# A third stage in chunks of 64 tokens: all its products on quadrants of TensorE, five inverse levels, a compact state, and semaphores cleared by ranges

## The chip, the cores and the metric

The program runs on all eight cores of one Trainium2 chip. Each core finishes two of the sixteen prompt tiles and one of the eight sample sequences, and carries the recurrence up to them itself, so there are no transfers between cores. The metric is the device time in microseconds of the slowest core. Before the change it was 1784.64 us, the median of three runs (1783.02 to 1789.71).

## The reference

The program is one inference step of a two-layer encoder for a prompt of 2048 rows and a sample batch of 8 sequences of 16 rows, 1024 channels wide. The first layer mixes tokens with the RWKV-7 recurrence over 16 heads of 64 channels:

```python
def step(S, inp):
    r_t, w_t, k_t, v_t, kk_t, a_t = inp
    sa = jnp.einsum('bhvk,bhk->bhv', S, -kk_t)
    S = (S * w_t[:, :, None, :] + sa[..., None] * (kk_t * a_t)[:, :, None, :]
         + v_t[..., None] * k_t[:, :, None, :])
    return S, jnp.einsum('bhvk,bhk->bhv', S, r_t)
```

The second layer is windowed attention over keys and values of the mixed rows. A core's prompt rows are put at the end of a stream of 2048 rows (zeros ahead where there are fewer), and it carries the state through all 16 tiles of 128 tokens; outputs are needed of the last three alone.

## The kernel before

The kernel is a row of stages, each a block in which every engine has a program written out by hand; semaphores order the engines, and between two stages `clear_semaphores` sets all of a stage's semaphores to zero. The stages on a core are A1 (projections, decays and the factors of the recurrence for all tiles, written to memory), A2 (values and gates of the tiles whose output this core makes), A3 (the recurrence itself), then the output of the first layer, the attention, and the second output.

**A2** takes four tiles of 128 rows (`TILES = T + 1 - PRE`): three of the prompt and one of the sample, which has 16 rows. A tile is 96 matmuls of 128x128 weights by 512 columns, in the order value, gate, value, gate (two halves of 512 channels each): per block of 128 channels one in float32 of the high part, one of the low part (lines 789, 790), and one in bfloat16 (line 791). In the first tile the products wait for the pieces of the weights, which VectorE and ScalarE cut into parts.

**A3** (`phase_a3`) takes one tile `t` of 128 tokens per step, `T` = 16 steps; `PRE` = 13 tiles only carry the state, the last three (`full`) also give outputs. In a step stand, for each of the 16 heads:

- `level` (lines 1396 to 1427): the inverse of a triangular 128x128 matrix by doubling blocks, `LEVELS` = 2, 4, 8, 16, 32, 64. On each level TensorE forms M (line 1412, 16 matmuls of 64 columns), VectorE masks it (1984), TensorE forms T and U (1422, 1424, 32 matmuls of 64 columns) and ScalarE copies them back (1738). Weights are 128x128 in float16. The heads go in two groups `g` of eight.
- `correct` (1429 to 1456): a residual (1439, 1440) and a correction (1455), four rounds of four heads, and among them the part `x` of the chain for this tile.
- `chain`: what needs the state: `x` (1460, 1467), `sa` (1508), `p` (1528), and in full tiles `rs` (1485) and `o`. They are float32, and each matmul stands in the trace as two instructions. `x`, `sa`, `o` have the 128 tokens as rows of the array and a half of its columns (form 128*64).
- `scores` of the next tile (1382, form 64*128, eight evictions of 512 columns by VectorE at 1944), `turn` (1393), and `values` (1542): the value projection of tile `t`, 48 matmuls 128x512, for which A1 left no room.

`plan` lays these units into the gaps between the level's products: `FILLS` = 4 slots in each of the 6 levels, 24 slots; `fill(g)` stands behind M of group `g`, `fill(2 + g)` behind its T. The values lie in slots 8 to 23, three matmuls in each; the chain of the tile before lies in slots 1, 2 (`sa`) and 5, 6 (`p`), scores in 3, 7, 11, 15.

The state `st` is 128x128 per pair of heads, of which the two diagonal 64x64 blocks are used; VectorE updates it once per step (2022, 2030). GpSimd subtracts the identity (1868) and forms the low part of the matrix (1876), four times each per tile. The order in every queue is that of the code; no scheduler moves anything.

Of the kernel before, what the change touches and what calls it, by code (L numbers as in the profile page):

```python
# [75 lines left out]
class Masks:  # L76


    NAMES = ["ident", "incl", "neg_lower", "strict", "s_incl", "s_neg_lower", "s_strict",
             "lev1", "lev2", "lev4", "lev8", "lev16", "lev32", "lev64", "lev1T"]  # L80

    def __init__(self, nc, ctx):
        self.all = ctx.enter_context(nc.sbuf_tensor("masks", [P, len(self.NAMES), P], F32))

        self.extra = {}

    def __getitem__(self, name):
        return self.extra[name] if name in self.extra else self.all[:, self.NAMES.index(name), :]

    def pair(self, name):  # L90

        at = self.NAMES.index(name)
        return self.all[:, at:at + 2, :]
# [33 lines left out]
def build_cum_masks(nc, m, pool, order):  # L127
# [9 lines left out]
    link(nc.gpsimd.tensor_scalar(m["cum_incl"][0:64, :], m["cum_incl"][0:64, :], -1.0, 0.0, ALU.add, ALU.add))  # L137
# [3 lines left out]
def build_tile_masks(nc, m, tools):  # L141

    link, keep = tools.link, tools.keep
    for sample in ("", "s_"):
        for name in ("incl", "strict", "neg_lower"):
            link(nc.gpsimd.memset(m[sample + name], -1.0 if name == "neg_lower" else 1.0))
            if sample:
                keep_sequences(keep, m[sample + name])
        keep(m[sample + "incl"], ALU.is_ge, 0, -1, LINE)
        keep(m[sample + "strict"], ALU.is_gt, 0, -1, LINE)  # L150
        keep(m[sample + "neg_lower"], ALU.is_gt, 0, 1, [[-1, P]])


def build_level_masks(nc, m, tools):
# [3 lines left out]
    for b in (1, 2, 4, 8, 16, 32, 64):  # L158
        v = m[f"lev{b}"].rearrange("p (g h i) -> p g h i", h=2, i=b)
# [5 lines left out]
        link(nc.gpsimd.tensor_tensor(m[f"lev{b}"], m[f"lev{b}"], m["ident"], ALU.subtract))  # L165
# [5 lines left out]
    link(nc.gpsimd.tensor_tensor(m["lev1T"], m["lev1T"], m["ident"], ALU.subtract))  # L171

# [7 lines left out]
def clear_semaphores(nc, sems):  # L180

    block = nc.Block()
    with block:

        @block.gpsimd
        def _(pool):
            for s in sems[0::4]:
                pool.sem_clear(s)

        @block.scalar  # L190
        def _(act):
            for s in sems[1::4]:
                act.sem_clear(s)

        @block.vector
        def _(dve):
# [866 lines left out]

# [2442 lines left out]
```

## Time and profile before

| | |
|---|---|
| median of three runs | 1784.64 us |
| the profiled execution, its own time | 1788.81 us |
| its span, core 7 (cores 0 to 7: 1764.6 to 1787.1) | 1787.1 us |
| stage A1, with the clearing after it | 0 to 505 |
| A2 | 505 to 621 |
| A3: before the first level, 16 steps, tail | 621 to 648, to 1328, to 1379 |
| first output, attention, second output | 1379 to 1787 |

How to read it: a profile shows the slowest core of one execution, so the sum in the prediction is made against 1788.81 and moved to the median at the end. A matmul's duration in the trace is its latency; matmuls overlap, so what one costs in a row of many is the distance between starts. A form such as 64*64 is the part of the array that holds the weights, rows by columns; the figure behind it is partitions by moving columns.

### The profile page before, as it was taken

Reading aid. Unit: us, or ns where it says so; the run is one execution under the profiler, and the core shown is the slowest. Engines: PE = TensorE matmul, PEld = TensorE weight load, DVE = VectorE, ACT = ScalarE, POOL = GpSimd, SP = SyncE. Lnnn points to the kernel's source line nnn. Section 1 sums busy time; section 2 is a strip of 40 time slices with the busy share of each in tenths; the row PEclk is TensorE's granted clock in tenths of the full one; section 3 lists DMA queues with packets and bytes.
Section 4 is the critical chain, followed back from the end, with each engine's and each line's share of the span. In section 5 each row is a group of like instructions: output and inputs, shape, how many; then the busy total and the mean of one; then the engine's idle time right before and its main releaser. Section 6 shows DMA issues by size and latency. Waiting matters only on the chain. (4 is left out here: it accounts for less than half of the span.)

```text
span 1787.1 us, 39439 instructions; the slowest of 8 cores (1764.6 to 1787.1 us)
## 1 busy us (share of the span) xinstructions
PE 1477.1 (83%) x16320; PEld 1064.9 (60%) x16320; DVE 1095.2 (61%) x1987; ACT 773.6 (43%) x1369; POOL 423.2 (24%) x317
## 2 busy tenths in 40 slices
PE   3898998999949769999999999988774699589587
PEld 2566666656525457777777777777663455266344
DVE  4887777877657356666666666666646442245442
ACT  4555566544444134444444544443332322244431
POOL 0212221210116243333333333322320122100011
PEclk7999999999969869999999999999887799689789
DMA  6253343367573232322222223223451810450350
GB/s 162 105 188 127 141 143 131 137 185 249 192 226 135 91 100 80 90 73 73 73 79 80 84 75 95 61 73 96 127 174 56 255 64 20 129 182 15 117 170 26
DMA packets 136682, 208.94 MB, mean 117 GB/s; under 512 B 57948, under 2 KB 61676, under 8 KB 136504
## 3 DMA queue, kind: packets, MB, share of 16 engines
q1 hardware_dynamic: 136504, 206.41, 36.9%
q8 instruction: 131, 2.15, 0.5%
q14 instruction: 47, 0.39, 0.1%
HBM read 146.10 MB, written 60.28 MB: 115 GB/s over the span
## 5 line engine op out<-in xcount | busy, mean ns | idle before, releaser
L1738 ACT CAST a_tu<-a_pm 128x512 f16<-128x512 f32 x192 | 113.3, 590 | 229.7 <-PE a_pu L1424 229.2
L619 POOL TENSOR_TENSOR a_rn<-a_ss,a_minus_half 128x8 f32<-128x8 f32 x34 | 82.8, 2436 | 397.1 <-DVE a_ss L693 397.1
L789 PE MATMUL a_pk<-a_wk,a_mix_high 128*128 128x512 f32 x272 | 149.6, 550 | 22.7 <-DVE a_wk_low L829 19.2
L1944 DVE TENSOR_TENSOR a_sc<-a_psc,masks 128x512 f32<-128x512 f32 x128 | 82.5, 686 | 114.7 <-PE a_psc L1382 96.3
L1868 POOL TENSOR_TENSOR a_sc<-a_sc,masks 128x512 f32<-128x512 f32 x64 | 93.5, 1462 | 240.2 <-DVE a_sc L1944 240.2
L1422 PE MATMUL a_pm<-a_tu,a_mp 128*128 128x64 f16 x1536 | 120.1, 195 | 29.3 <-DVE a_mp L1984 29.3
L1984 DVE TENSOR_TENSOR a_mp<-a_pm,masks 128x512 f16<-128x512 f32 x192 | 124.5, 681 | 24.9 <-PE a_pm L1412 24.7
L1422 PEld LDWEIGHTS a_pm<-a_tu,a_mp 128*128 128x128 f16 x1536 | 101.1, 99 | 58.0 <-DVE a_mp L1984 41.5
L1424 PE MATMUL a_pu<-a_mp,a_tu 128*128 128x64 f16 x1536 | 119.0, 195 | 0.0
L1738 ACT CAST a_tu<-a_pu 128x512 f16<-128x512 f32 x192 | 114.7, 598 | 0.0
L790 PE MATMUL a_pk<-a_wk,a_mix_low 128*128 128x512 f32 x272 | 108.1, 397 | 0.0
L791 PE MATMUL a_pk<-a_wk_low,a_mix_rough 128*128 128x512 bf16 x272 | 106.8, 393 | 0.0
L1424 PEld LDWEIGHTS a_pu<-a_mp,a_tu 128*128 128x128 f16 x1536 | 100.9, 99 | 5.7
L1412 PE MATMUL a_pm<-a_tu,a_na 128*128 128x64 f16 x1536 | 76.4, 196 | 17.6 <-ACT a_tu L1738 14.7
L1412 PEld LDWEIGHTS a_pm<-a_tu,a_na 128*128 128x128 f16 x1536 | 57.9, 99 | 50.3 <-issue 21.7
L549 ACT COPY a_stage<-a_pout 128x512 f32<-128x512 f32 x110 | 62.0, 583 | 45.6 <-PE a_pout L458 44.4
L1382 PE MATMUL a_psc<-a_fac_t,a_fac_a 64*128 64x128 f32 x512 | 60.3, 314 | 21.9 <-DMA a_fac_k<-factors 17.7
L1876 POOL TENSOR_TENSOR a_n_low<-a_sc,a_na 128x512 f16<-128x512 f32 x64 | 74.1, 1187 | 15.6 <-PE a_pm L1440 15.6
L1542 PE MATMUL a_pch<-wv,a_mix_low 128*128 128x512 f32 x208 | 72.0, 427 | 0.0
L789 PEld LDWEIGHTS a_pk<-a_wk,a_mix_high 128*128 128x128 f32 x272 | 54.4, 200 | 27.5 <-issue 19.4
L791 PEld LDWEIGHTS a_pk<-a_wk_low,a_mix_rough 128*128 128x128 bf16 x272 | 26.2, 96 | 74.7 <-issue 74.7
L1542 PE MATMUL a_pch<-wv,a_mix_high 128*128 128x512 f32 x208 | 67.3, 425 | 0.0
(502 smaller groups left out, 4139.7 us busy)
## 6 DMA issues: line engine op xcount, KB each, us to landing
factors<-a_stage SPq DMA_DIRECT2D x110, 256.0 KB, 2.4
a_wr<-in_a_w_in SPq DMA_DIRECT2D x8, 2048.0 KB, 9.2
a_xs<-in_x_tiles SPq DMA_DIRECT2D x21, 516.0 KB, 4.0
tok_b<-a_bh SPq DMA_DIRECT2D x34, 256.0 KB, 2.5
tok_k<-a_kh SPq DMA_DIRECT2D x34, 256.0 KB, 4.2
a_fac_a<-factors SPq DMA_DIRECT2D x16, 512.0 KB, 4.1
a_fac_t<-factors SPq DMA_DIRECT2D x16, 512.0 KB, 4.3
a_fac_k<-factors SPq DMA_DIRECT2D x16, 512.0 KB, 5.4
```

The costliest lines, as they stand in the source:

```text
L619: nc.gpsimd.tensor_tensor(rn[:, :], ss[:, :], minus_half[:, :].to_broadcast([P, HH]), ALU.pow).then_inc(rn_ready, 1)
L789: nc.tensor.matmul(out, high[:, j, :], w_high[:, j, cols], start=(j == 0), stop=False)
L790: nc.tensor.matmul(out, low[:, j, :], w_high[:, j, cols], start=False, stop=False)
L791: last = nc.tensor.matmul(out, rough[:, j, :], w_low[:, j, cols], start=False, stop=(j == n - 1))
L1412: last = nc.tensor.matmul(pm[g][:, i * HD:(i + 1) * HD].rearrange("p (n c) -> p n c", c=b), na[t % 2][:, h, :], half_cols(tu_t[:, h, 1, :] ...
L1422: nc.tensor.matmul(pm[g][:, cols].rearrange("p (n c) -> p n c", c=b), mp[l][:, h, :], half_cols(tu_t[:, h, 0, :], b, 0), start=True, stop= ...
L1424: last = nc.tensor.matmul(pu[g][:, cols].rearrange("p (n c) -> p n c", c=b), tu_t[:, h, 0, :], half_cols(mp[l][:, h, :], b, 1), start=True ...
L1542: last = nc.tensor.matmul(out, left[:, j, :], right[:, j, cols], start=first, stop=final)
L1738: last = nc.scalar.copy(half_cols(tu[t % 2][:, group[g], i, :], b, i), src)
L1868: nc.gpsimd.tensor_tensor(a, a, m["ident"].unsqueeze(1).to_broadcast([P, 4, P]), ALU.subtract).then_inc(nega_ready, 1)
L1944: nc.vector.tensor_tensor(sc[:, 0:2 + t % 2:1 + t % 2, 4 * q + e:4 * q + 4:2, :], psc[e][:, :].rearrange("p (i n c) -> p n i c", i=2, n=2) ...
L1984: nc.vector.tensor_tensor(half_cols(mp[l][:, group[g], :], b, 1), pm[g][:, :].rearrange("p (h n c) -> p h n c", h=HH, c=b), mask, ALU.mult ...
```

## The change

A tile of 128 tokens is now two chunks of 64, chunk `u` on the partitions `side[u]`. Every product of A3 but the values has weights of 64x64 on one quadrant of the array. The inverse is made of each 64x64 block, so there are five levels; M of a group has 16 matmuls (8 heads by 2 chunks) of 32 columns, T and U 32. Residual, correction and turn have 64 columns. The level's outputs lie side by side in one bank `pl[g]` of a group, 256 columns each, and ScalarE and VectorE take 256 columns where they took 512. GpSimd's subtractions and the evictions of scores are half as many.

The state is [128, 8, 64], and it is updated once per chunk. So the chain has two rounds in each tile, one for each chunk in order: x from the state, `solve` (sa), `update` (p), and in full tiles `output`. The part of x that needs no state (`x_values`) is done for both chunks at once.

The values have a bank of their own (`pv`) and start at slot 0: 24 of them over slots 0 to 8 and 24 over 9 to 18, of 20 slots. The first chunk's `x_state` comes at the end of a step. The mixing of the next tile's rows (`mix_rows`) on VectorE comes at level index 2.

```diff
@@ clear_semaphores
-        @block.gpsimd
-        def _(pool):
-            for s in sems[0::4]:
-                pool.sem_clear(s)
...
         @block.scalar
         def _(act):
-            for s in sems[1::4]:
-                act.sem_clear(s)
...
-        @block.tensor
-        def _(pe):
-            for s in sems[3::4]:
-                pe.sem_clear(s)
+            for first, end in zip(starts, ends):
+                act.sem_clear(range(first, end))
@@ phase_a2
-        TILES = T + 1 - PRE
+        TILES = T - PRE
+            def s_product(k):
+
+                pe.wait_ge(s_mix_ready, k + 1)
+                pe.wait_ge(s_rough_ready, k + 1)
+                w, w_low = ((wv, wv_low), (wg, wg_low))[k]
+                for mat, src in ((w.bitcast(F32), s_whole[k]), (w_low, s_rough[k])):
+                    for j in range(NB):
+                        for i in range(GROUPS):
+                            last = nc.tensor.matmul(s_out[k][lanes(i), :], src[:, j, :], mat[:, j, channels_of(i)],
...
             for t in range(TILES):
                 for h in range(2):
                     for k in (V, G):
                         product(t, h, k)
+                        if t == 0 and h == 1:
+                            s_product(k)
@@ phase_a3
-LEVELS = (2, 4, 8, 16, 32, 64)
+LEVELS = (2, 4, 8, 16, 32)
-        SA_SLOTS, P_SLOTS, V_SLOTS = (1, 2), (5, 6), (8, 24)
-        SCORE_SLOTS, FULL_SCORES, TURN_SLOTS = (3, 7, 11, 15), (3, 7, 11, 15), (18, 24)
+        SCORES, TURNS, V_SLOTS = (4, 8), (15, 18), ((0, 9), (9, 19))
+        LINKS = (("sa", 0, 0), ("p", 0, 3), ("x", 1, 6), ("sa", 1, 8), ("p", 1, 11))
+        FULL_LINKS = (("rs", 0, 0), ("sa", 0, 1), ("rs", 1, 3), ("os", 0, 4), ("o", 0, 5), ("p", 0, 7), ("x", 1, 10), ("sa", 1, 12), ("os", 1, 14), ("o", 1, 15), ("p", 1, 17))
+                    for i in range(HH):
+                        for u in range(2):
+                            h, out = g * HH + i, level_out(g, 0)[side[u], i * 32:(i + 1) * 32]
+                            last = nc.tensor.matmul(out.rearrange("p (n c) -> p n c", c=b), na[t % 2][side[u], h, :],
+                                                    half_cols(tu_t[side[u], h, 1, :], b, 1), start=True, stop=True)
+            def x_state(c, u):
+                pe.wait_ge(xv_filled, c + 1)
+                wait(pe, state_ready, 2 * c + u)
...
+                for j in range(NB):
+                    for e in range(2):
+                        last = nc.tensor.matmul(pch[e][side[u], j_cols(j)], fac_a[c % 3][side[e], j, side[u]], st[side[e], j, :], start=False, stop=(j == NB - 1))
+            def solve(c, u):
+                pe.wait_ge(x_ready, c * 4 + 2 * u + 2)
+                pe.wait_ge(cor_ready, c * 2 + 2)
+                for h in range(NH):
+                    last = nc.tensor.matmul(pch[h % 2][side[u], j_cols(h // 2)], ufin[side[u], h, :], xs[side[u], h_cols(h)], start=True, stop=True)
+            def update(c, u):
+                pe.wait_ge(tok_loaded, (c + 1) * 32)
+                pe.wait_ge(sa_ready, c * 4 + 2 * u + 2)
+                wait(pe, state_sum, 2 * c + u)
+                for j in range(NB):
+                    for k, right in ((1, tok_v[c % 2]), (0, sa)):
+                        for e in range(2):
+                            cols = h_cols(2 * j + e)
+                            last = nc.tensor.matmul(pp[side[e], j_cols(j)], tok[side[u], k, cols], right[side[u], cols], start=(k == 1), stop=(k == 0))
```

Buffers follow: `fac_a` has three, `fac_r` and `tok_v` two. In A1 the decays at the ends of chunks are stored from one array (rows 63 and 127). The sample's tile of A2 is replaced by `s_product`: the sample's columns are taken as 32 instead of 128, and the four quarters of the output channels run on four column groups of the array, 64 matmuls for the values and 64 for the gates, with small operations on GpSimd, ScalarE and VectorE for its inputs and gates.

How rows move on TensorE, at three places. First, the seam of two steps of A3 that carry state only. Before, from the last part of x (`a_pch<-a_tok,a_sc`) over the two last corrections (1455) to M of the next step, `sa` in slot 1 and the first T:

```order
L1467 MATMUL a_pch<-a_tok,a_sc 64x64 x4
L1455 MATMUL a_psc<-a_sa,a_tu_7366 128x128 x8
...
L1455 MATMUL a_psc<-a_sa,a_tu_7366 128x128 x8
L1412 MATMUL a_pm<-a_tu_7365,a_na_7363 128x64 x16
L1508 MATMUL a_pch<-a_xs,a_ufin 64x64 x16
L1422 MATMUL a_pm<-a_tu_7365,a_mp_7367 128x64
L1424 MATMUL a_pu<-a_mp_7367,a_tu_7365 128x64
```

Now the products of x with the values are one run of 32 (1533), then both corrections (1515), x of chunk 0 from the state (1543), M of group 0 (1476), `solve` of chunk 0 (1566), values (1607):

```order
L1533 MATMUL a_pch<-a_tok_v,a_sc 64x64 x32
L1515 MATMUL a_psc<-a_res,a_tu_7276 64x64 x32
L1543 MATMUL a_pch<-a_st,a_fac_a 64x64 x16
L1476 MATMUL a_pl<-a_tu_7277,a_na_7275 64x32 x16
L1566 MATMUL a_pch<-a_xs,a_ufin 64x64 x16
L1607 MATMUL a_pv<-wv,a_mix_high 128x512 x3
L1476 MATMUL a_pl<-a_tu_7277,a_na_7275 64x32 x16
L1607 MATMUL a_pv<-wv,a_mix_high 128x512 x3
```

`sa` moved from behind both groups' M to between them, it is of chunk 0 only, and values stand in the slots from the first one on.

Second, the middle of the same step. Before, values stand between M of the two groups and a turn behind:

```order
L1542 MATMUL a_pch<-wv,a_mix_low 128x512 x3
L1412 MATMUL a_pm<-a_tu_7366,a_na_7364 128x64 x8
L1542 MATMUL a_pch<-wv,a_mix_low 128x512 x3
L1412 MATMUL a_pm<-a_tu_7366,a_na_7364 128x64 x8
L1393 MATMUL a_psc<-a_ident,a_na_7363 128x128 x4
```

Now the scores (1446), all on four quadrants, share a slot with values, and a slot has two or three values with quadrant matmuls (1476, 1489) on both sides:

```order
L1607 MATMUL a_pv<-wv_low,a_mix_rough 128x512 x3
L1476 MATMUL a_pl<-a_tu_7276,a_na_7274 64x32 x16
L1446 MATMUL a_psc<-a_fac_t,a_fac_a 64x64 x4
L1446 MATMUL a_psc<-a_fac_a,a_fac_k 64x64 x4
...
L1607 MATMUL a_pv<-wv_low,a_mix_rough 128x512 x2
L1476 MATMUL a_pl<-a_tu_7276,a_na_7274 64x32 x16
L1607 MATMUL a_pv<-wv,a_mix_high 128x512 x3
L1489 MATMUL a_pl<-a_tu_7276,a_mp_7280 64x32 x2
L1489 MATMUL a_pl<-a_mp_7280,a_tu_7276 64x32 x2
```

So each slot has a passage from 64-wide products to 128-wide ones and back, where before level products and values had one form.

Third, A2. Before, the last rows of its fourth tile and the end of the stage:

```order
L789 MATMUL a_pg<-a_wg,a_mix_g_high 128x512
L790 MATMUL a_pg<-a_wg,a_mix_g_low 128x512
L791 MATMUL a_pg<-a_wg_low,a_mix_g_rough 128x512
L843 UNCONDITIONAL_BRANCH
L200 UNCONDITIONAL_BRANCH
```

Now the stage ends one tile sooner, and in tile 0 a packed product stands behind the second value product and one behind the second gate product (names with `s_out`):

```order
L794 MATMUL a_pv<-wv_low,a_mix_v_rough 128x512
L974 MATMUL a_s_outv<-wv,a_s_wholev 32x256 x32
L974 MATMUL a_s_outv<-wv_low,a_s_roughv 32x256 x32
L792 MATMUL a_pg<-a_wg,a_mix_g_high 128x512
...
L794 MATMUL a_pg<-a_wg_low,a_mix_g_rough 128x512
L974 MATMUL a_s_outg<-a_wg,a_s_wholeg 32x256 x32
L974 MATMUL a_s_outg<-a_wg_low,a_s_roughg 32x256 x32
L792 MATMUL a_pv<-wv,a_mix_v_high 128x512
```

What moved is the sample's share: 96 matmuls of 512 columns at the end became two runs of 64 of 256 columns inside the first tile.

## Rows read from the trace of the kernel before

**Rows 1.** First part: busy us, share of the span, instructions.
```profile
PE 1477.1 (83%) x16320; PEld 1064.9 (60%) x16320; DVE 1095.2 (61%) x1987; ACT 773.6 (43%) x1369; POOL 423.2 (24%) x317
```

**Rows 2.** Stretches: length, then busy time (instructions) of engines, clock, DMA share, GB/s.
```profile
505.00:620.80 115.80, 92.25 (x384) 51.79 (x384) 71.05 (x113) 42.75 (x50) 49.65 (x68) 0.91 0.44 149
620.80:648.00 27.20, 10.22 (x80) 8.63 (x81) 12.71 (x18) 7.96 (x7) 7.05 (x5) 0.50 0.53 134
936.60:978.00 41.40, 38.30 (x695) 30.98 (x692) 27.91 (x53) 19.82 (x37) 14.55 (x10) 1.00 0.28 79
1185.00:1225.40 40.40, 30.78 (x633) 28.09 (x630) 25.29 (x45) 16.14 (x32) 10.36 (x8) 0.87 0.39 119
1225.40:1275.30 49.90, 40.17 (x874) 36.38 (x871) 33.33 (x55) 18.20 (x36) 13.24 (x9) 0.97 0.39 102
1275.30:1328.40 53.10, 40.36 (x797) 36.67 (x797) 26.04 (x48) 18.50 (x35) 9.90 (x6) 0.84 0.41 116
1328.40:1378.90 50.50, 28.67 (x466) 24.71 (x465) 33.93 (x56) 15.21 (x29) 9.58 (x5) 0.75 0.36 124
```

**Rows 3.** Timeline of TensorE at a step's start: start, duration, work, xcount, idle.
```profile
937.69 1.15 PE L1508 MATMUL a_pch<-a_xs,a_ufin 128*64 128x64 f32 x32 [0.77 <-DVE a_ufin L1998]
938.78 0.20 PE L1422 MATMUL a_pm<-a_tu,a_mp 128*128 128x64 f16 x1
...
939.24 0.19 PE L1424 MATMUL a_pu<-a_mp,a_tu 128*128 128x64 f16 x1
...
939.36 1.15 PE L1508 MATMUL a_pch<-a_xs,a_ufin 128*64 128x64 f32 x32
940.44 0.20 PE L1422 MATMUL a_pm<-a_tu,a_mp 128*128 128x64 f16 x1
```

**Rows 4.** Waits of TensorE in a steady step, 936.6 to 978: total, times, longest.
```profile
PE a_pm L1422 <- DVE a_mp L1984: 1.3, 1, 1.3
PE a_pm L1412 <- ACT a_tu L1738: 1.1, 2, 0.6
```

**Rows 5.** Runs of one kind of matmul: durations, first and last start, form.
```profile
L1382 PE MATMUL a_psc<-a_fac_t,a_fac_a x8: 272/272/373, 959.5 to 960.1; 64*128 64x128 f32 x8
...
L1614 PE MATMUL a_pm<-a_s_fac,a_s_st x63: 206/206/227, 1329.0 to 1330.8; 64*64 64x16 f32 x63
...
L3111 PE MATMUL b_pq<-b_wg,b_s_xT x64: 379/379/403, 1637.8 to 1641.1; 128*32 128x256 f32 x64
L3111 PE MATMUL b_pq<-b_wg_low,b_s_rough x32: 272/273/273, 1641.3 to 1642.0; 128*32 128x256 bf16 x32
```

**Rows 6.** Weight loads of TensorE by form, 648 to 1395: busy, mean ns.
```profile
L1422 PEld LDWEIGHTS a_pm<-a_tu,a_mp 128*128 128x128 f16 x1536 | 101.1, 99 | 58.0 <-DVE a_mp L1984 41.5 <-issue 7.2
...
L1614 PEld LDWEIGHTS a_pm<-a_s_fac,a_s_st 64*64 64x64 f32 x64 | 2.1, 135 | 0.6 <-issue 0.6
```

**Rows 7.** Weight loads of 32 columns by form, 1637.7 to 1642.2.
```profile
L3111 PEld LDWEIGHTS b_pq<-b_wg,b_s_xT 128*32 128x32 f32 x64 | 2.0, 110 | 1.4 <-issue 0.2
L3111 PEld LDWEIGHTS b_pq<-b_wg_low,b_s_rough 128*32 128x32 bf16 x32 | 0.9, 97 | 0.2
```

**Rows 8.** Stretch of one whole tile of the second stage, columns as in rows 2.
```profile
585.41:607.60 22.19, 22.19 (x97) 12.70 (x96) 7.46 (x8) 2.37 (x5) 6.18 (x4) 1.00 0.19 72
```

**Rows 9.** VectorE's row of mixing in the steady step: busy us, mean ns.
```profile
L1967 DVE SCALAR_TENSOR_TENSOR a_mix<-a_mix,a_mu,a_x_rows 128x128 f32<-128x128 f32 x8 | 2.2, 346 | 0.0
```

**Rows 10.** Waits of TensorE with the longest totals in steps 13 and 15.
```profile
PE a_pm L1422 <- DVE a_mp L1984: 7.0, 3, 3.0
...
PE a_pch L1460 <- DMA a_tok<-tok_v: 3.2, 1, 3.2
```

**Rows 11.** Waits of TensorE in the second stage, 505 to 620.
```profile
PE a_pg L789 <- DVE a_wg_low L829: 4.2, 3, 1.7
```

**Rows 12.** Four score rounds before tile 0: durations, first and last start.
```profile
L1382 PE MATMUL a_psc<-a_fac_t,a_fac_a x32: 417/417/579, 630.8 to 642.5; 64*128 64x128 f32 x32
```

**Rows 13.** Waits of SyncE's queue at the end of the stages.
```profile
SPq L183 <- PEq L183: 15.3, 6, 3.9
```

More of the change, by code:

```diff
@@ L1381, in scores @@
-                            cols = slice((2 * i + n) * P, (2 * i + n + 1) * P)
-                            last = nc.tensor.matmul(psc[e][:, cols], left[half, j, :], right[half, j, :], start=True, stop=True)
+                            for u in range(2):
+                                j, cols = 4 * q + i, slice((2 * i + k) * HD, (2 * i + k + 1) * HD)
+                                last = nc.tensor.matmul(psc[e][side[u], cols], left[side[e], j, side[u]], right[side[e], j, side[u]], start=True, stop=True)
@@ L1532, in values, with link @@
+            def link(c, part, u):
+                {"rs": reads, "sa": solve, "os": output, "o": output_scored, "p": update, "x": x_state}[part](c, u)
             def values(t, h, part, j):
@@ L1543, in values @@
-                if final:
+                last = nc.tensor.matmul(pv[:, :], left[:, j, :], right[:, j, cols], start=(part == 0 and j == 0), stop=(part == 2 and j == NB - 1))
+                if j == NB - 1 and part == 2:
                     last.then_inc(v_filled, 1)
+                elif j == NB - 1 and h == 1:
+                    last.then_inc((high_used, low_used)[part], 1)
             def plan(t):
-                slots = [[] for _ in range(len(LEVELS) * FILLS)]
-                def spread(units, first, end):
-                    for i, unit in enumerate(units):
-                        slots[first + i * (end - first) // len(units)].append(unit)
@@ L1555, in links @@
-                def links(part):
-                    return [(chain, t - 1, part, j) for j in range(TWOS if part == "rs" else NB)]
-                if t > 0 and full(t - 1):
-                    for part, at in (("rs", FULL_RS), ("sa", FULL_SA), ("o", FULL_O), ("p", FULL_P)):
-                        spread(links(part), *at)
-                elif t > 0:
-                    for part, at in (("sa", SA_SLOTS), ("p", P_SLOTS)):
-                        for i, slot in enumerate(at):
-                            slots[slot] += links(part)[4 * i:4 * i + 4]
+                slots = [[] for _ in range(SLOTS)]
@@ L1565, in plan @@
+                c = t - 1
+                if t > 0:
+                    for part, u, slot in FULL_LINKS if full(c) else LINKS:
+                        slots[slot].append((link, c, part, u))
+                score_slots, turn_slots = (FULL_SCORES, FULL_TURNS) if t > 0 and full(c) else (SCORES, TURNS)
                 if t < T - 1:
-                    for q in range(TWOS):
-                        slots[FULL_SCORES[q] if t > 0 and full(t - 1) else SCORE_SLOTS[q]].append((scores, t + 1, q))
-                    spread([(turn, t + 1, q) for q in range(4)], *TURN_SLOTS)
+                    for q in range(2):
+                        slots[score_slots[q]].append((scores, t + 1, q))
+                        slots[turn_slots[q]].append((turn, t + 1, q))
@@ L1793, in take_o, with take, take_x, take_sa @@
-            def take_o(c):
-                act.wait_ge(o_filled, nth(c))
+            def take(dst, u, ready, scale=1.0):
+                for e in range(2):
+                    src = pch[e][side[u], :].rearrange("p (j n) -> p j n", n=HD)
+                    nc.scalar.mul(of_parity(dst[side[u], :], e), src, scale).then_inc(ready, 1)
+            def take_x(c, u):
+                act.wait_ge(x_filled, 2 * c + u + 1)
+                take(xs, u, x_ready)
+            def take_sa(c, u):
+                act.wait_ge(sa_filled, 2 * c + u + 1)
+                wait(act, p_filled, 2 * (c - 1) + u + 1 if c else 0)
+                take(sa, u, sa_ready, -1.0)
```

1119 lines of the change are left out of this document (596 added, 523 removed).

## The prediction, made before the changed kernel ran

> **What bounds the kernel now.** The page comes first: TensorE is busy 1477 of 1787 us, no other engine over two thirds of it [rows 1]. That is an average over stages, so the stretches come next. A steady step of the third stage (one of the twelve whose ends lie 41.4 us apart) has TensorE busy 38.3 of 41.4 us at full clock, VectorE 27.9, ScalarE 19.8, GpSimd 14.6 [rows 2]: TensorE sets it, with little waiting. The steps of tiles 13, 14, 15 and the tail take 40.4, 49.9, 53.1 and 50.5 us, with TensorE busy 30.8, 40.2, 40.4 and 28.7 [rows 2]: there latency counts too. The timeline of a step's start then shows what a product costs in a row of many, and the waits what remains.
>
> **Paces of TensorE.** Sixteen float16 matmuls of 64 columns go from 938.78 to the last at 939.24: 29 ns each. `sa`, 32 float32 instructions on two column halves, starts at 939.36 and the next product at 940.44, 1.08 us; a pair of instructions has 58 ns, which makes 0.93 [rows 3]. So a passage into a narrower form costs 939.36 - 938.78 - 0.46 = 0.12 us and the way back 0.15, together 0.27. On 64*64 quadrants the sample's reads run 63 instructions in 1.8 us, 29 ns each, always two quadrants in turn [rows 5]: 58 ns on one quadrant, and two run side by side. Its moving side is 16 columns only, so the 58 ns are the load of 64 float32 columns.
>
> The changed level products load 64 float16 columns on a quadrant; no row shows that. A 64-column float32 load lasts 135 ns, a 32-column one 110, a 32-column bfloat16 one 97 [rows 6, 7]: 25 ns for 32 float32 columns leaves a fixed part of 85, and 12 for 32 bfloat16 ones. So 64 columns of 16 bits take some 25 ns, and I take 29 ns per pair of quadrants (the lower bound, the pace of all small products here). The upper bound is the 58 ns of float32.
>
> **The steady step, worked out.** Per tile after the change, in us:
> - M 80 pairs 2.3, T and U 160 pairs 4.6 (five levels), before 2.8 and 5.6 (six).
> - Values 48 matmuls: half of 22.2, the whole tile of the second stage [rows 8], 11.1, as before.
> - Passages: values stand in 19 slots, each with 64-wide products on both sides, 19 x 0.27 = 5.1. Before there were ten passages (two `sa`, two `p`, four scores, two x), 2.7, and 1.2 for float32 loads between level products.
> - Scores 128 instructions on four quadrants at 58/4: 1.9. Before, four rounds of some 0.9 (272 ns latency each, sixteen instructions [rows 5]): 3.6.
> - x: 64 instructions for the values on two quadrants and 32 per chunk from the state on two, 1.9 + 1.9 = 3.7; before 3.6.
> - `sa`: 16 matmuls, 32 instructions per chunk, all on the one quadrant of that chunk, 1.87, twice: 3.7. Before 1.9. Here the two chunks don't overlap, since the second needs the state of the first.
> - `p`: 64 instructions per chunk on two quadrants, 1.87, twice: 3.7. Before 1.9.
> - Residual, correction, turn on two quadrants at 29 ns per pair: 0.9 + 0.5 + 0.5. Before 1.8 + 0.9 + 0.9.
>
> Sum 38.0 after, and 38.0 before as well. Before, waits add 1.3 + 1.1 [rows 4] + 0.77 for `sa` [rows 3], 3.2 in all: 41.2 of the 41.4 measured, so the way of counting holds. After, I count 4.4: `solve` of chunk 0 stands right behind x_state and one group's M (0.23 us) and has to wait for ScalarE to take x, 1.1; that of chunk 1 has a slot of values ahead, 0.8; T of the third level stands behind `mix_rows` on VectorE, eight times 346 ns = 2.8 [rows 9], less some 0.9 of cover, 1.9; residual and x 0.6. Together 42.4, or 1.0 longer, in 13 steps **+13 us**. Bounds per step: -2 (the passages cost the 0.1 of a float32 load, or the waits are covered) to +4.
>
> The Trainium skill says the same of the passages in principle: in TensorEngine Tiling (Array Packing), Key Properties, changing the tiling mode drains the engine. The trace has it at 0.27 us for both ways [rows 3].
>
> **Steps 13 to 15 and the tail.** No values, so no passages. Levels, chain, scores and the rest make 21.9 us; in tiles with output come rs 1.9 (128 instructions on four quadrants), os 1.9 (64 on two) and o 7.4 (64 per chunk on one quadrant, 3.7, twice), 33. Step 13 waits 7.0 us for VectorE's masks [rows 10]; these are 256 columns instead of 512 and a level fewer, so I take 9 for all waits: 31 against 40.8. Steps 14 and 15: 33 + 8 = 41 each against 49.6 and 53.2, which also held 3.2 us for a late load of the values [rows 10], now loaded into a second buffer ahead. Together **-30 us**. The tail has no next tile beneath it, and its `output` runs on one quadrant, 3.7 us per chunk in turn with `solve` and `update`: **+8 us**, between 0 and +14. The granted clock here is 0.87, 0.84, 0.75 [rows 2]; if less work lowered it further, 10 us of this go.
>
> **Before tile 0.** Four rounds of scores take from 630.8 to 642.5 [rows 12], 3.5 each; now two. With fewer evictions **-8 us** (the -7 of two rounds, -1 for the rest).
>
> **Second stage.** One tile of 22.2 us goes [rows 8]. In come two packed products: like the attention's, 64 float32 instructions in 3.4 us and 32 of bfloat16 in 0.9 [rows 5], 4.3 each, 8.7. They stand where TensorE waits 4.2 us for weight pieces [rows 11], so 1 or 2 may be hidden; but they also delay what follows if their inputs are late. **-14 us**, -10 to -18.
>
> **Clearing.** SyncE waits 15.3 us in six places for TensorE's clears [rows 13]; one to three range clears remain, some 0.4 us each: **-13 us**, nothing beside it.
>
> The other edits (masks, ends, three `fac_a`) lie on no path: 0. Sum: 13 - 30 + 8 - 8 - 14 - 13 = -44. From 1788.8, the profiled execution's own time, to 1744.8; that execution is 4.2 above the median, so **1741 us**.
>
> **Rivals.**
> - *Slow weight loads.* If a 64-column float16 load on a quadrant paces at the 58 ns of float32, 304 pairs per tile (240 in levels, 64 in residual, correction and turn) cost 29 ns more, 8.7 us per step: 13 steps 113 and, half hidden by waits, 10 more in the last: 1864 us, slower. It decides against the change from some 41 ns per pair. For it: the level's present 29 ns are for 128-wide weights, another path. Against: the bfloat16 load of 32 columns is 13 ns shorter than float32's [rows 7].
>
> The Trainium skill speaks for this rival: TensorE: Matmul & The Clock Gate, Weight-path perf modes, gives fast weight load to 128 weights that are not float32, and TensorEngine Tiling (Array Packing), Restrictions, says that column tiling turns it off; LDWEIGHTS there is columns/1.2 ns, an estimate of 53 ns for 64 columns. The trace agrees for float32 and shows less for bfloat16.
> - *One bank, two row halves.* Both chunks write the same bank from different row halves of the array. If they exclude each other, 64-column products cost twice: residual, correction, turn +1.8, x_values +1.9, 3.7 per step, some +50: 1791 us, no change. Against: the sample's reads alternate quadrants into one bank at 29 ns, but with 16 columns, where exclusion would not show [rows 5]. Level products of 32 columns would still fit into 29 ns.
>
> The Trainium skill has this rule in TensorEngine Tiling (Array Packing), Gotcha 1: different row tiles cannot access one PSUM bank at the same time.
> - *Waits vanish.* Values in every slot cover all latencies but the mixing, and a passage costs less: -3 per step, 1702 us.
>
> **Numbers.** Main case (1720 to 1775) 0.53; waits vanish 0.14; one bank 0.10; slow loads 0.19; 0.04 for others, half slower. A measurement here tells 0.5%, 9 us, from no change: faster is under 1775.7, slower over 1793.6. Faster 0.53 + 0.14 + 0.03 of the bank case and others = 0.70; same 0.08; slower 0.19 + 0.03 = 0.22. The range leaves out slow loads and little else: 1698 to 1812.
>
> **What would show it.** Level pairs 29 ns apart; 19 passages of 0.27; `sa` 1.9 us per chunk; steady steps of 42 to 43 us; steps 13 to 15 at 31, 41, 41; the second stage 14 us shorter; clearing under 1 us. The prediction is wrong if level products stand 50 ns or more apart, or if a chunk's chain (x_state, solve, update, state) is not ready at its slot and a step waits for it.

## The result and the profile after

The changed kernel takes **1920.5 us** (median of four runs, 1914.4 to 1959.5), against 1783.8 before: 1.0748 times the time before, 95% interval 1.0708 to 1.0788. In some executions the cores of one die run at a lower granted clock and take some per cent longer; the ratios, and the medians of the experiments, leave these out, and the changed kernel's median is then 1919.4. Forecast were 1741 us and a gain of 2.4%; it became 7.5% slower, and worse than the worst rival (1864). The profiled execution has a span of 1919.8 us on core 5; the page's first lines:

```profile
span 1919.8 us, 52691 instructions; the slowest of 8 cores (1896.9 to 1919.8 us)
...
PE 1615.8 (84%) x23360; PEld 1160.2 (60%) x23360; DVE 906.3 (47%) x1683; ACT 688.5 (36%) x1339; POOL 334.5 (17%) x273
```

TensorE has 43% more instructions than before and only 139 us more busy time [rows 1]. The stretches with the columns of [rows 2]: second stage, start of the third, the steady steps 2 and 3, steps 13, 14, 15, and the tail:

```profile
497.90:606.40 108.50, 80.48 (x480) 45.51 (x480) 61.64 (x93) 38.05 (x45) 52.37 (x88) 0.88 0.47 152
606.40:629.80 23.40, 5.13 (x160) 4.65 (x161) 8.99 (x19) 5.02 (x6) 6.58 (x4) 0.50 0.53 138
722.90:779.80 56.90, 51.68 (x1119) 39.03 (x1114) 17.67 (x35) 14.77 (x34) 10.00 (x7) 0.73 0.22 58
779.80:828.50 48.70, 43.26 (x1118) 32.35 (x1114) 17.58 (x35) 14.77 (x34) 8.36 (x7) 0.89 0.25 68
1296.60:1340.40 43.80, 37.40 (x1069) 36.92 (x1064) 15.01 (x27) 11.80 (x30) 4.80 (x4) 0.57 0.38 111
1340.40:1401.50 61.10, 49.04 (x1394) 47.89 (x1390) 16.98 (x32) 13.75 (x34) 4.81 (x4) 0.73 0.29 81
1401.50:1463.50 62.00, 56.26 (x1239) 55.12 (x1235) 17.25 (x35) 15.44 (x36) 9.85 (x6) 0.58 0.36 111
1463.50:1527.40 63.90, 45.36 (x699) 40.71 (x696) 31.97 (x51) 19.27 (x36) 10.51 (x6) 0.64 0.23 83
```

What to see here is the column of the clock, the third from the right. A steady step had 1.00 before [rows 2]; now step 2 has 0.73 and takes 56.9 us, step 3 has 0.89 and takes 48.7, with the same work. Over the twelve steps from the end of step 0 it is 0.81, and they take 631.5 us, where they took 496.5 before (12 x 41.4):

```profile
665.10:1296.60 631.50, 571.32 (x13262) 428.88 (x13256) 209.35 (x412) 176.27 (x407) 106.64 (x72) 0.81 0.23 61
```

The balance, after less before, from the ends of the stages and steps: twelve steady steps +135; steps 13 to 15 +3, +12, +9; tail +13; start of the third stage with step 0 -9; second stage -12; clearing -11.5; the first stage +1 and the later ones -7 make the rest of 133. The second stage itself, from its first instruction to its last, takes 107.9 us (498.5 to 606.4) and took 120.2 (499.3 to 619.5); its row in [rows 2] begins 5.7 us into it and can't be set beside the one above.

The new products themselves cost what the prediction said. Rows of single groups on TensorE, as in [rows 5] (1489 is one half of T and U, 1566 `solve`, 1533 x_values, 1446 scores):

```profile
L1489 PE MATMUL a_pl<-a_tu,a_mp x16: 179/179/200, 786.3 to 786.7; 64*64 64x32 f16 x16
...
L1566 PE MATMUL a_pch<-a_xs,a_ufin x32: 218/218/267, 782.1 to 784.0; 64*64 64x64 f32 x32
...
L1533 PE MATMUL a_pch<-a_tok_v,a_sc x64: 218/218/267, 826.1 to 827.9; 64*64 64x64 f32 x64
...
L1446 PE MATMUL a_psc<-a_fac_a,a_fac_k x32: 218/218/218, 791.3 to 792.1; 64*64 64x64 f32 x32
```

T and U of one group are 16 float16 matmuls of this name and 16 of the other, from 786.3 to 786.8: 16 pairs of quadrants in 0.47 us, 29 ns each. `solve` of one chunk: 32 instructions from 782.1 to 784.0, 58 ns each on one quadrant. x_values: 64 instructions from 826.1 to 827.9 on two quadrants in different row halves, which in the code (`pch[e][side[u]...]`) write one bank in turn, each its own half of the partitions: still 58 ns per pair. Scores: 64 instructions on four quadrants in 0.9 us. A passage is a little dearer than 0.27. The timeline of TensorE between two value groups:

```profile
784.12 0.96 PE L1607 MATMUL a_pv<-wv,a_mix_high 128*128 128x512 f32 x3
785.02 0.42 PE L1476 MATMUL a_pl<-a_tu,a_na 64*64 64x32 f16 x16
785.37 0.50 PE L1607 MATMUL a_pv<-wv,a_mix_high 128*128 128x512 f32 x1
```

Three value products take 0.90 us instead of 3 x 0.228, and M 0.35 instead of 0.23: a passage there and back is 0.33 us with float32 values (0.22 with bfloat16).

And the waits of TensorE in ten steady steps, as in [rows 4]:

```profile
PE a_pl L1489 <- DVE a_mp L2075: 31.1, 10, 3.2
PE a_pch L1566 <- ACT a_xs L1804: 16.3, 20, 1.0
PE a_pv L1607 <- ACT a_tok_v L1820: 3.2, 10, 0.3
```

Before T of the fourth level stands one wait of 3.1 us per step (forecast 1.9, and before the third), before `solve` two of 0.8 on the average, the longest 1.0. The clock falls in two places: behind the 3.1 us wait in eleven of the twelve steps (in step 12 no rows are mixed and that wait isn't there), and at the seam of two steps, some 4 us behind a step's end and behind the first wait for `solve`, in eight of the twelve. One step cut at the places where the clock changes:

```profile
779.30:808.00 28.70, 26.70 (x742) 21.24 (x736) 6.42 (x13) 10.23 (x23) 4.53 (x3) 1.00 0.24 59
808.00:814.20 6.20, 2.98 (x41) 1.72 (x43) 6.13 (x14) 0.00 (x0) 1.30 (x1) 0.86 0.49 172
814.20:822.70 8.50, 8.50 (x122) 4.89 (x122) 2.96 (x6) 2.76 (x6) 0.00 (x0) 0.50 0.23 64
822.70:824.60 1.90, 1.90 (x81) 1.43 (x82) 0.69 (x1) 0.65 (x2) 0.00 (x0) 0.99 0.00 0
```

For 28.7 us all is at full clock. From 808.0 to 814.2 TensorE works 3.0 of 6.2 us: it waits for VectorE, which updates the state, takes the scores and runs the eight instructions of `mix_rows` ahead of the masks. Behind the wait the clock is at 0.50, the level of 1.2 GHz, until 822.7, with TensorE busy all the time.

### The profile page after: what moved, and what is told of

It is laid out like the page before. It is cut to its first block and busy times, and to the rows that moved or that the text cites. A ratio compares the mean times of both kernels' runs of the same rounds, so it can differ in the third digit from the quotient of the medians.

```text
span 1919.8 us, 52691 instructions; the slowest of 8 cores (1896.9 to 1919.8 us)
## 1 busy us (share of the span) xinstructions
PE 1615.8 (84%) x23360; PEld 1160.2 (60%) x23360; DVE 906.3 (47%) x1683; ACT 688.5 (36%) x1339; POOL 334.5 (17%) x273
## 3 DMA queue, kind: packets, MB, share of 16 engines
q8 instruction: 185, 3.03, 0.7%
## 5 line engine op out<-in xcount | busy, mean ns | idle before, releaser
L1798 ACT CAST a_tu<-a_pl 128x256 f16<-128x256 f32 x320 | 103.4, 375 | 451.9 <-PE a_pl L1489 451.9
L1489 PEld LDWEIGHTS a_pl<-a_tu,a_mp 64*64 64x64 f16 x2560 | 115.2, 127 | 104.7 <-issue 60.9
L1489 PE MATMUL a_pl<-a_tu,a_mp 64*64 64x32 f16 x2560 | 131.5, 196 | 39.1 <-DVE a_mp L2075 38.2
L1489 PE MATMUL a_pl<-a_mp,a_tu 64*64 64x32 f16 x2560 | 128.1, 194 | 0.9 <-issue 0.9
L1489 PEld LDWEIGHTS a_pl<-a_mp,a_tu 64*64 64x64 f16 x2560 | 116.3, 128 | 1.7 <-issue 1.7
L793 PE MATMUL a_pk<-a_wk,a_mix_low 128*128 128x512 f32 x272 | 107.9, 397 | 0.0
L1607 PE MATMUL a_pv<-wv,a_mix_low 128*128 128x512 f32 x208 | 89.1, 527 | 0.0
L1476 PE MATMUL a_pl<-a_tu,a_na 64*64 64x32 f16 x2560 | 85.9, 194 | 3.1 <-issue 2.6
L1607 PE MATMUL a_pv<-wv,a_mix_high 128*128 128x512 f32 x208 | 84.4, 515 | 4.2 <-ACT a_tok_v L1820 4.2
L1592 PE MATMUL a_pp<-a_tok_v,a_tok 64*64 64x64 f32 x1024 | 83.7, 255 | 0.0
L1592 PE MATMUL a_pp<-a_sa,a_tok 64*64 64x64 f32 x1024 | 82.1, 253 | 0.0
```

What stands on the lines that cost most here:

```text
L793: nc.tensor.matmul(out, low[:, j, :], w_high[:, j, cols], start=False, stop=False)
L1476: last = nc.tensor.matmul(out.rearrange("p (n c) -> p n c", c=b), na[t % 2][side[u], h, :], half_cols(tu_t[side[u], h, 1, :], b, 1), start ...
L1489: last = nc.tensor.matmul(out.rearrange("p (n c) -> p n c", c=b), lhsT, rhs, start=True, stop=True)
L1592: last = nc.tensor.matmul(pp[side[e], j_cols(j)], tok[side[u], k, cols], right[side[u], cols], start=(k == 1), stop=(k == 0))
L1607: last = nc.tensor.matmul(pv[:, :], left[:, j, :], right[:, j, cols], start=(part == 0 and j == 0), stop=(part == 2 and j == NB - 1))
L1798: last = nc.scalar.copy(half_cols(tu[t % 2][:, group[g], i, :], b, i), src)
```

## The experiments

Two theories stood against each other. **W**: waits of TensorE bring the clock down, and the low clock is most of the loss. **Q**: products on 64x64 quadrants do so little on the array that the clock falls whatever the waits. Every kernel below was timed beside the kernel before, which took 1784.8 to 1787.5 us there.

### The mixing ahead of the state

```diff
                     if l == 2:
+                        if t + 1 < PRE:
+                            mix_rows(t + 1)
                         if c >= 0:
                             take_state(c, 1)
                         take_scores(t + 1, 1)
-                        if t + 1 < PRE:
-                            mix_rows(t + 1)
```

> The changed kernel with one move on VectorE: in level index 2 it mixes the next tile's rows ahead of the state and the scores, in time in which it sat idle 4.6 us, not behind them. The changed kernel takes 1920 us; in each of its steady steps TensorE stands 3.2 to 3.9 us before T of the fourth level, and the granted clock falls to its lower level right behind, for 10 us or more. Theory W (waits in which nothing runs bring the clock down, and the low clock is most of the loss): the wait is gone, the fall behind it too, 3.5 + 5 us per step, 12 steps, so 1820 us (1790 to 1850), steps near 44 us. Theory Q (products of 64x64 on quadrants do so little on the array that the clock falls whatever the waits): only the 3.5 us per step come back, 1878 us, and the clock over the steady steps stays at 0.8 or below.

Measured: 1846.4 us (ratio to before 1.032, interval 1.026 to 1.039), 73 less than the changed kernel. Its twelve steady steps, columns as above:

```profile
651.60:1219.90 568.30, 520.54 (x13211) 403.51 (x13253) 204.66 (x412) 176.22 (x407) 106.07 (x72) 0.89 0.25 68
```

568 us instead of 631, clock 0.89. Steps without a fall take 42.0 to 44.1 us; of nine falls in these steps seven lie 3.6 to 4.6 us behind a step's end, at the seam. The late ones are gone but for two, which stand behind stops of 4.1 and 0.8 us that no semaphore explains (last section). The time is at the upper end of what W gave, since the seam falls stayed; Q's 1878 is out.

### The solve one slot later

```diff
-        LINKS = (("sa", 0, 0), ("p", 0, 3), ...
+        LINKS = (("sa", 0, 1), ("p", 0, 3), ...
```

> The changed kernel with the solve of chunk 0 one slot later (slot 1 instead of 0), so that three value products and M of the second group lie ahead of it and cover the wait for ScalarE's eviction of x (0.8 to 1.0 us). The changed kernel takes 1920 us. Theory W: the falls of the clock at the start of most steps follow this wait; they go or become fewer, 1 us of wait and 4 to 8 us of low clock in nine of twelve steps: 1850 us (1830 to 1890). Theory Q: the wait alone, 1 us per step: 1908 us, the clock falls at the seam as before, since residual, x, correction and solve are one long run of quadrant products.

Measured: 1876.7 us (1.050, 1.042 to 1.057), 43 less: in W's range (1830 to 1890), and Q's 1908 is out.

```profile
662.60:1247.70 585.10, 536.90 (x13261) 405.26 (x13256) 208.51 (x412) 176.27 (x407) 106.50 (x72) 0.86 0.25 66
```

Here no fall at a seam is left: all eleven lie 31 to 34 us behind a step's end, right behind the mixing wait, one in each step, and last 13.7 or 17.1 us. The steps take 48.9 to 50.1 us each, and the one step with neither mixing wait nor fall 40.9. Of the 8 to 9 us between them 3.1 are the wait, so a late fall costs 5 to 6.

### Useless wide products in the wait

```diff
                         for what, *which in planned[4 * l + k]:
                             what(*which)
+                        if l == 3 and k == 1 and 0 < t < PRE - 1:
+                            for i in range(14):
+                                nc.tensor.matmul(pch[0][:, :], wv_low[:, 0, 0:P], wv_low[:, 0, 0:HALF], start=True, stop=True)
```

> The changed kernel with 14 useless matmuls of 128x128 by 512 columns in bfloat16 (216 ns each, 3.0 us) put into slot 13 of every step with values, where TensorE waits 3.2 to 3.9 us for VectorE. Their result goes to a bank whose content is not used any more. The wait itself stays. Theory W: the work is free since it lies in the wait, the clock no longer falls behind it, and 5 us of each of 12 steps come back: 1860 us (1830 to 1885) in spite of 36 us more work. Theory Q: the clock falls as before or a little less, 1915 to 1930 us. If the loss were the wait and not the clock, 1920 us as well.

Measured: 1865.4 us (1.044, 1.036 to 1.053), 54 less than the changed kernel, with 33 us more work on TensorE (14 x 11 x 0.216). The twelve steps, and one of them without a fall:

```profile
673.20:1250.60 577.40, 548.28 (x13416) 409.31 (x13409) 209.49 (x412) 176.30 (x407) 105.82 (x72) 0.92 0.24 67
...
861.20:906.30 45.10, 42.69 (x1126) 31.79 (x1123) 17.57 (x36) 14.77 (x34) 9.07 (x7) 1.00 0.26 74
```

Clock 0.92; the seven falls left lie at the seam. T comes no sooner than it did, only the time ahead of it isn't idle, and a step at full clock takes 45.1 us: this is what the waits alone would have cost. It is the cleanest evidence for W: it was the clock behind the wait that cost, more than the wait.

### Both moves

The two diffs above together.

> The changed kernel with both moves: mixing ahead of the state on VectorE, and the solve of chunk 0 in slot 1. Each alone took away one kind of fall of the clock: with the first the late ones, with the second those at the seam, and steps without any fall took 42.0 to 42.5 us. Theory W (the waits bring the clock down): no falls are left in the twelve steady steps, each 41.5 to 42.0, against 52.6 in the changed kernel, -130 us: 1790 us, the same as before the change. Rival: the gains don't add, because with quadrant products alone the clock has little reserve and falls elsewhere: 1810 to 1830 us.

Measured: 1799.4 us (1.0076, 1.0046 to 1.0107), between W's 1790 and the rival's 1810. Seven steps of the slowest core, 882.8 to 1172.9, then steps 13, 14, 15; and the wait for `solve` in those seven:

```profile
882.80:1172.90 290.10, 278.09 (x7749) 214.05 (x7745) 118.52 (x238) 102.49 (x237) 60.40 (x42) 1.00 0.27 76
1172.70:1214.70 42.00, 32.44 (x1071) 31.68 (x1064) 14.79 (x27) 11.47 (x30) 4.86 (x5) 0.72 0.40 116
1214.70:1272.70 58.00, 48.31 (x1388) 47.16 (x1384) 16.86 (x31) 13.76 (x34) 4.81 (x4) 0.74 0.29 80
1272.70:1336.40 63.70, 54.43 (x1241) 53.27 (x1236) 17.37 (x35) 15.45 (x36) 9.84 (x6) 0.62 0.37 112
```

```profile
PE a_pch L1566 <- ACT a_xs L1804: 5.1, 7, 0.7
```

The seven steps are at full clock throughout, 41.4 us each, the same as before the change. All products but the values are on quadrants there; Q as it was put, whatever the waits, is refuted for the steady steps. On seven of the eight cores the twelve steps take 498 to 511 us, with a clock of 0.98 or more. The median stays 9 us above the expectation: core 5, the slowest, has three falls, behind stops of 2.1, 1.3 and 4.7 us that no semaphore explains (last section), the longest of 23.9 us behind a stop inside a run of `update`. Steps 13 to 15 took 164 us there, little less than in the changed kernel (167).

### The same wait in the kernel before

```diff
+                    if l == 2 and 0 < t < PRE - 1:
+                        same = m["ident"].unsqueeze(1).to_broadcast([P, 4, P])
+                        for i in range(6):
+                            nc.vector.tensor_tensor(spare[:, i // 2, i % 2 * HALF:(i % 2 + 1) * HALF].rearrange("p (i c) -> p i c", i=4), same, same, ALU.add)
```

> The kernel before, with a wait put in: in steps 1 to 11 of the third stage VectorE does six useless additions of 128x512 (690 ns each, 4.1 us) ahead of its masks of the fourth level, so that TensorE waits there some 3 us, with value products on both sides and all products 128 wide as they were. Before, these steps run at full clock throughout, 41.4 us each. Theory W (a wait of 3 us is enough to bring the clock down, quadrants are not needed): each of the 11 steps gets 3 us of wait and a fall of the clock of 7 to 17 us, 3.5 to 8 us more: 1784 + 70 to 120, so about 1880 us. Theory Q (it takes the quadrant products' little work around the wait): 3 us per step only, 1817 us, and the clock stays up in the steady steps.

Measured: 1859.2 us (1.040, 1.038 to 1.042); the eleven steps take 47.5 to 48.0 us where they took 41.4. The waits in the steps, and a step around its wait:

```profile
PE a_pm L1422 <- DVE a_mp L1984: 62.1, 22, 4.4
```

```profile
803.00:810.00 7.00, 4.85 (x59) 3.21 (x57) 5.03 (x7) 2.27 (x5) 1.65 (x1) 1.00 0.01 2
810.00:816.80 6.80, 4.60 (x49) 3.68 (x51) 2.75 (x5) 2.47 (x5) 0.00 (x0) 0.50 0.00 0
816.80:830.00 13.20, 13.20 (x194) 9.93 (x194) 10.11 (x17) 5.99 (x12) 3.96 (x3) 1.00 0.25 81
```

The waits for the masks come to 5.6 us per step, of which 1.3 were there before [rows 4]; behind them the clock falls in each of the steps, although nothing is on quadrants. But it is back after 3.4 or 6.8 us, where the changed kernel's late falls last 10 to 17 (the fall above: 10.2). So each step loses 4.3 us of wait and 2.0 by the clock. A wait of this length starts the fall, wide or narrow. How long it lasts differs with what comes behind; this is read from two kernels that differ in more than that, and no run varied it alone. For short waits the two kernels differ as well: the kernel before has waits of up to 1.3 us in its steady steps and no fall, while behind waits of 0.8 to 1.0 us for `solve`, among quadrant products, the changed kernel's clock falls at eight of twelve seams. So W without Q's share isn't the whole account. The expectation was too high by 20 us because it took the lengths of the changed kernel.

### Wide products in steps 13 to 15

```diff
+                        if t >= PRE and k % 2:
+                            for i in range(2):
+                                nc.tensor.matmul(pv[:, :], na[t % 2][:, 0:2, :].rearrange("p h c -> p (h c)"), na[t % 2][:, 0:HH, :].rearrange("p h c -> p (h c)"), start=True, stop=True)
```

> The kernel with both moves, and in steps 13 to 15 (without value products, where the clock is at its lower level about half of the time: 43.8, 61.0 and 62.0 us) two useless matmuls of 128x128 by 512 columns in float16 in every second slot, in front of the waits: 20 per step, 4.3 us of work and some 3 us of passages. Theory W: they lie in the waits and keep the clock up, so that these steps come to 35, 46 and 47 us: 35 to 40 us less than without them, 1752 us. Rival: waits are not what lowers the clock here but the quadrant products: 7 us more per step, 20 us more than without them.

Measured: 1808.6 us (two runs; 1.0115, 1.0061 to 1.0170), by the ratios 7 us more than without them, which the intervals don't tell from no difference. Steps 13 to 15 of the slowest core:

```profile
1174.20:1221.00 46.80, 42.03 (x1089) 34.03 (x1084) 14.90 (x27) 11.72 (x30) 4.88 (x5) 0.67 0.35 104
1221.00:1281.90 60.90, 53.26 (x1410) 46.53 (x1407) 16.98 (x32) 13.76 (x34) 4.80 (x4) 0.79 0.30 83
1281.90:1350.60 68.70, 62.78 (x1264) 54.08 (x1262) 17.02 (x34) 15.47 (x36) 9.85 (x6) 0.62 0.30 99
```

46.8, 60.9 and 68.7 us, clock 0.67 to 0.79; on the eight cores the three steps take 150 to 176 us in sum, without them 154 to 166. W's 35 to 40 us less did not come: two wide products per second slot don't hold the clock here. On single cores they do for a step (core 0: step 13 at 0.95).

> The kernel with both moves, and in steps 13 to 15 as many useless matmuls of 128x128 by 512 columns as a steady step has value products: 48 in float16, in the same 19 slots, 10.4 us of work and some 5 us of passages per step. With both moves alone these steps take 41.9, 58.0 and 63.7 us at a granted clock of 0.7; 20 such matmuls per step in ten slots gave 46.8, 61.0 and 68.6. Theory D (a wait brings the clock down, and it stays down as long as only thin quadrant products follow; dense work holds it or brings it back, as in the steady steps): the clock is above 0.95, the steps come to 42, 54 and 54 us, 10 to 15 us less in all in spite of 45 us more work. Rival (these steps have so many waits of 1 to 4 us that the clock falls whatever lies between): 55 us, 72 and 76, 35 to 40 us more.

```diff
+            def wide(t, h, part, j):
+
+                nc.tensor.matmul(pv[:, :], na[t % 2][:, 0:2, :].rearrange("p h c -> p (h c)"), na[t % 2][:, 0:HH, :].rearrange("p h c -> p (h c)"), start=True, stop=True)
...
-                if t < PRE:
+                if True:
...
-                        units = [(values, t, h, part, j) for part in range(3) for j in range(NB)]
+                        units = [(values if t < PRE else wide, t, h, part, j) for part in range(3) for j in range(NB)]
```

Measured: 1800.4 us (1.0070, 1.0048 to 1.0093), as with both moves alone (1.0076): theory D's 10 to 15 us less did not come, and neither did the rival's 35 to 40 more. In the trace the steady steps have a clock of 0.87 to 0.94, so only the steps in question are read, on core 1, which has the best clock of its die in them:

```profile
1183.00:1222.80 39.80, 37.90 (x1117) 27.49 (x1111) 15.12 (x27) 11.83 (x30) 4.81 (x4) 1.00 0.42 122
1222.80:1282.40 59.60, 52.98 (x1435) 40.95 (x1430) 17.72 (x32) 13.88 (x34) 4.80 (x4) 0.94 0.30 78
1282.40:1337.70 55.30, 49.97 (x1295) 38.14 (x1293) 16.23 (x33) 15.61 (x36) 9.86 (x6) 0.97 0.42 129
```

39.8, 59.6 and 55.3 us at 1.00, 0.94, 0.97, where with both moves alone core 1 had 43.9, 59.2, 61.5 at 0.61, 0.65, 0.58. Over all eight cores the clocks of the three steps are 0.79 to 1.00, 0.81 to 0.94 and 0.85 to 1.00, against 0.61 to 0.77, 0.65 to 0.85 and 0.52 to 0.75 without the added products; the sums are 153 to 166 us against 154 to 166. Dense wide work does hold the clock up, and 144 more products, by estimate 31 us and some 15 us of passages, cost nothing in the end because the rest runs faster. Less this added work the three steps of core 1 are about 109 us, close to the forecast of 113. That difference is an estimate, not measured: a kernel that keeps the clock without added work in these steps wasn't found.

### Clears, and the second stage

> The kernel before with the clears by ranges on ScalarE alone, nothing else changed. The prediction's term is -13 us, as the six clearing stretches of 13.8 us in all end and some 0.3 us each remain: 1771 us. Rival: the time is the barrier between the blocks and not the clears: 1781 us or more.

Edit: `clear_semaphores` as in the change, in the kernel before. Measured: 1772.0 us (0.9910, 0.9882 to 0.9939), 15.5 less than the kernel before beside it, 16 by the ratio (11 to 21); the term was -13. After the change SyncE's row of [rows 13] reads

```profile
SPq L201 <- PEq L201: 4.2, 6, 1.0
```

> The kernel before with clears by ranges and the packed sample product in the second stage, its third stage untouched. The prediction's term for the second stage is -14 us, the trace of the changed kernel shows it 12 us shorter: 1764 us, 12 below the clears alone. Rival: the sample's part comes back as a wait elsewhere: no less than 1773 us.

Edit: `phase_a2` as in the change on top of that. Measured: 1764.6 us (0.9894, 0.9826 to 0.9962). The expected time came, but the step from the clears alone is only 7 us by the medians and 3 by the ratios, whose intervals are wider than that. The traces tell more: the second stage takes 105 to 110 us on the eight cores, and 116 to 119 with the clears alone, 11 less on the average. The term was -14. The two packed products of the changed kernel:

```profile
L974 PE MATMUL a_s_outv<-wv,a_s_wholev x64: 379/384/635, 539.8 to 544.6; 128*32 128x256 f32 x64
...
L974 PE MATMUL a_s_outg<-a_wg,a_s_wholeg x64: 379/379/403, 551.5 to 554.8; 128*32 128x256 f32 x64
```

The second runs at the forecast pace, 3.3 us, like the attention's [rows 5]. The first takes 4.8: TensorE waits 3.0 us for ScalarE's rough copy of the sample just ahead of it, and behind the wait the clock is at its lower level from 539.4 for 3.4 us.

### Values in ten slots

```diff
-                        first, end = V_SLOTS[h]
+                        at = ((0, 1, 3, 5, 7, 9), (11, 13, 15, 17))[h]
...
-                            slots[first + i * (end - first) // len(units)].append(unit)
+                            slots[at[i * len(at) // len(units)]].append(unit)
```

> The kernel with both moves, and the 48 value products of a step in 10 slots (0, 1, 3, 5, 7, 9 with four each, 11, 13, 15, 17 with six) where they were in 19. A passage to the values and back costs 0.33 us in the changed kernel with float32 values and 0.22 with bfloat16. If nothing else happens nine passages less are 2.6 us per step, 13 steps: 34 us less than with both moves alone, 1756 us. Rival: the slots without values leave waits for the evictions open, 0.3 us each, and the clock falls again: 1790 to 1810 us.

Measured: 1771.3 us (0.9895, 0.9848 to 0.9942), 28 less than with both moves alone by the medians and 32 by the ratios, for 34 expected, and 1% faster than the kernel before. Steady steps and their waits:

```profile
658.90:1141.50 482.60, 458.81 (x13263) 373.24 (x13257) 203.87 (x412) 173.14 (x407) 106.29 (x72) 0.98 0.30 80
```

```profile
PE a_pch L1566 <- ACT a_xs L1804: 5.6, 11, 0.5
PE a_pl L1476 <- issue: 4.8, 3, 3.4
PE a_pl L1489 <- issue: 4.3, 3, 2.6
PE a_pv L1607 <- issue: 3.2, 2, 1.8
```

Three of the twelve steps, without a stop, take 38.4 to 38.6 us, 3 less than before the change; on the average a step takes 40.2 here, and the twelve 472 to 485 us on the eight cores, where they took 496.5. The lead over the kernel before is no more than what the clears and the second stage give by themselves (0.9894), as steps 13 to 15 stay slow (152 to 167 us, before 139 to 147). A third stage of this kind up to step 12 with the old one behind it wasn't tried.

## Why the prediction was wrong

- **The paces: right.** 29 ns for pairs of float16 quadrants, 58 for float32 ones, `solve` and `update` twice as long as before: as worked out. The rival of slow loads fell. The Trainium skill (TensorE: Matmul & The Clock Gate, LDWEIGHTS (loading the stationary operand)) gives columns/1.2 ns, an estimate of 53 ns for 64 columns; the measured 29 decides, at least for float16 on quadrants. The rival of one bank fell too, with x_values at 58 ns per pair. The Trainium skill, TensorEngine Tiling (Array Packing), Gotcha 1, has different row tiles exclude each other from a bank; the measured pace decides, and shows no such loss for these two quadrants.
- **Passages: near.** 0.33 us with float32 values and 0.22 with bfloat16, for 0.27.
- **The steady step, "1.0 longer, in 13 steps +13 us": this step failed.** It became 11.2 us longer, 52.6 us for a forecast of 42.4. At full clock the changed step would be 45.1 us, as the step with useless products in its wait shows. So 2.7 us were missing in the sum: 1.2 in the mixing wait, and most of the rest in the work (TensorE is busy 39.7 us in a step with both moves, for 38.0; 19 passages at up to 0.33 are 1 of it). The other 7.5 us are the clock, which the sum put at nothing: it is at its lower level for 20 of 52.6 us (0.81 on the average). I had read 1.00 from the row of the old step and kept it for the new one, though the list of waits that I made for it had one of 1.9 us behind the mixing (measured 3.1) and 1.1 at `solve`, where the old step had 1.3 at most. I had the sign in hand: step 13 before stood at 0.87 with waits of up to 3.0 us [rows 2, 10], and I priced that as 10 us in the last steps only.
- **The mixing wait, "less some 0.9 of cover, 1.9".** It was 3.1, because VectorE's state and scores stand ahead of the mixing and begin only when `update` of chunk 1 ends; I had counted the mixing alone.
- **Steps 13 to 15, "-30": failed, +23.** The clock is 0.57, 0.73, 0.58, where it was 0.87, 0.97, 0.84. With dense filling the rest comes to an estimated 109 us for the 113 forecast, which speaks for the clock as the main part. What starts its falls in these steps was not tested: filling the waits thinly changed nothing that the times could tell.
- **Tail +8, measured +13, within its bounds and at a clock of 0.64; start -8, -9 with step 0; second stage -14, -12; clearing -13, -11.5 in the trace and some -15.5 by itself.** These four were near.
- The range failed with the clock, which neither the main case nor a rival held; the rival for slower had the right sign by another cause.

## What to carry to other kernels

A granted clock of 1.00 in a row belongs to the order of work in that row. When a change makes TensorE faster between two evictions, puts more on VectorE ahead of a mask, or removes wide products behind a wait, price the clock as well: here a wait of 3 to 4 us cost 2 us more in wide work and 5 to 8 us more in narrow work. Two repairs worked here: do side work in the idle time ahead of the late operand, and let wide products, the useful ones first, stand in the wait.

## What the runs showed of the hardware that was not expected

- In the steady steps a fall behind a wait lasts 3.4 to 6.8 us in the old kernel's products and 10 to 17 us when mostly quadrant products with values follow. In steps 13 to 15 of the changed kernel, which have no values but further waits, falls last 31 to 51 us (37.5, 30.7 and 51.2 the longest of each step); 64 one-quadrant float32 instructions of `output` take 6.6 us at the lower level.
- Steps whose products are all on quadrants, but for the 48 value products, stay at full clock when their waits are short: 290 us with both moves.
- TensorE now stops without any semaphore, in the middle of runs of equal instructions ("issue" in the waits above): 4.7 us in a steady step with both moves, 4.8 us in step 14 of the changed kernel. The kernel before has no such stop over 0.5 us in its third stage. TensorE runs 43% more instructions, and the code queue moves 3.03 MB instead of 2.15; in these two stops a 16 KB packet of code landed in the stop, 9 to 10 us after the one before, where 3 to 7 is common with both moves. That the code came late is a possible cause, and no experiment tested it; in the changed kernel's slower steps such a distance of 9.5 us (917.9 to 927.4) passed without a stop. With both moves these stops stand ahead of all three falls that core 5 still has.
